# A hybrid encoder layer on 8 cores: the masks of the third dilation group as a matmul, and the denominators' logarithm in token order

**Profile.** One profiled execution on the slowest core, in us unless ns is written; L12 is line 12 of the kernel. 1 busy time (PEld: TensorE's weight loads), 2 busy tenths in 40 slices (PEclk: granted clock), 3 DMA queues, 4 the chain that ended last, 5 costly groups with the idle time before them and its releaser, 6 DMA issues.

```text
span 3922.5 us, 64917 instructions; the slowest of 8 cores (3913.1 to 3922.5 us)
## 1 busy us (share of the span) xinstructions
PE 3789.1 (97%) x23896; PEld 1914.7 (49%) x23896; DVE 1843.3 (47%) x2644; ACT 1450.1 (37%) x2401; POOL 1049.0 (27%) x1049
## 2 busy tenths in 40 slices
PE   7999999999989999999989999999999899999998
PEld 3444466644554444444434444666455544444444
DVE  3121446668884444121542214466688744532215
ACT  4101244477775222101331013444777742321012
POOL 2010224346770012000321002234476611110002
PEclk9999999999999999999999999999999999999999
DMA  6152332433434333222433214225243434332212
GB/s 138 24 83 32 88 68 47 93 88 65 72 82 95 69 78 46 37 42 37 117 103 61 38 23 115 44 58 111 62 79 60 97 75 76 67 52 39 38 23 90
DMA packets 254629, 265.74 MB, mean 68 GB/s; under 512 B 161648, under 2 KB 181360, under 8 KB 252016
## 3 DMA queue, kind: packets, MB, share of 16 engines
q0 software_dynamic: 65232, 127.00, 21.7%
q1 hardware_dynamic: 189088, 134.58, 12.3%
HBM read 318.25 MB, written 57.67 MB: 96 GB/s over the span
## 4 chain that ended last, share of the span: by engine, by line
PE 89%; DVE 4%; issue 2%; ACT 2%; DMA 1%; POOL 1%; SPq 0%; DVEq 0%; POOLq 0%; ACTq 0%
PE ps L467 89%; DVE arena L467 4%; ACT arena L467 2%; POOL arena L467 1%; DMA arena<-x 0%; DMA arena<-w1a 0%; DMA arena<-scr_v 0%; ACT L467 0%; SPq L467 0%; DVEq L466 0%; ACTq L466 0%; POOLq L484 0%; POOLq L466 0%; DVEq L484 0%; SPq L466 0%
## 5 line engine op out<-in xcount | busy, mean ns | idle before, releaser
L467 PE MATMUL ps<-arena 128*128 128x512 bf16 (+6 forms) x23896 | 3789.1, 319 | 124.3 <-DVE arena L467 75.6
L467 PEld LDWEIGHTS ps<-arena 128*128 128x128 bf16 x23896 | 1914.7, 99 | 1998.5 <-issue 248.2
L467 ACT ACTIVATE arena<-ps 128x512 bf16<-128x512 f32 (+6 forms) x1347 | 815.9, 638 | 1694.4 <-PE ps L467 1668.7
L467 DVE TENSOR_TENSOR arena<-ps,arena 128x512 f32<-128x512 f32 (+4 forms) x936 | 736.3, 799 | 1422.2 <-PE ps L467 1351.8
L467 POOL TENSOR_TENSOR arena<-arena 128x512 f32<-128x512 bf16 (+4 forms) x592 | 805.6, 1376 | 764.8 <-ACT arena L467 359.4
L467 ACT ACTIVATE arena<-arena 128x512 f32<-128x512 f32 (+5 forms) x719 | 429.9, 614 | 342.1 <-DVE arena L467 303.6
L467 DVE SCALAR_TENSOR_TENSOR arena<-ps,arena 128x512 f32<-128x512 f32 (+3 forms) x496 | 343.6, 700 | 373.7 <-PE ps L467 349.9
L467 DVE TENSOR_TENSOR arena<-arena 128x512 bf16<-128x512 f32 (+4 forms) x432 | 372.3, 873 | 51.7 <-ACT arena L467 12.0
L467 ACT ACTIVATE arena<-ps,arena 128x512 f32<-128x512 f32 (+2 forms) x256 | 160.5, 647 | 347.9 <-PE ps L467 343.2
L467 DVE SCALAR_TENSOR_TENSOR arena<-arena 128x512 bf16<-128x512 f32 (+3 forms) x304 | 229.9, 820 | 43.6 <-ACT arena L467 37.3
L467 POOL DMA_DIRECT2D arena<-wst x120 | 68.2, 568 | 517.9 <-PE ps L467 512.1
(11 more groups left out here) (16 smaller groups left out, 33.6 us busy)
## 6 DMA issues: line engine op xcount, KB each, us to landing
arena<-wst POOLq DMA_DIRECT2D x120, 256.0 KB, 4.4
arena<-w1a POOLq DMA_DIRECT2D x88, 256.0 KB, 5.0
arena<-w2a POOLq DMA_DIRECT2D x88, 256.0 KB, 4.6
arena<-x SPq DMA_DIRECT2D x32, 512.0 KB, 6.7
scr_x<-arena SPq DMA_DIRECT2D x8, 2048.0 KB, 11.0
arena<-scr_x SPq DMA_DIRECT2D x32, 512.0 KB, 9.1
out<-arena SPq DMA_DIRECT2D x28, 512.0 KB, 4.2
scr_v<-arena SPq DMA_DIRECT2D x48, 256.0 KB, 2.9
```

The lines of the kernel that those rows point to most:

```text
L467: ins = getattr(eng, rec.name)(**rec.kwargs)
```

**Old kernel.**

| | us |
|---|---|
| median of 3 runs (lowest to highest) | 3931.39 (3927.96 to 3935.42) |
| profiled execution, its own time | 3924.01 |
| span of its slowest core (all cores: 3913.1 to 3922.5) | 3922.5 |
| TensorE matmul, busy | 3789.1 (97%) |
| VectorE, busy | 1843.3 (47%) |
| ScalarE, busy | 1450.1 (37%) |
| GpSimd, busy | 1049.0 (27%) |
| TensorE idle, ended by VectorE | 75.6 |

**Computes.**

```python
def banded_attention(q, k, v, radius):      # once per residue class of the dilation
    ...
    s = jnp.einsum('...nqd,...nkd->...nqk', qb, kw).astype(jnp.float32)
    ...
    valid = ((jnp.abs(qpos[:, :, None] - kpos[:, None, :]) <= radius)
             & (kpos[:, None, :] >= 0) & (kpos[:, None, :] < n))
    s = jnp.where(valid, s, NEG)
    m = jnp.max(s, axis=-1, keepdims=True)
    p = jnp.exp(s - m)
    l = jnp.sum(p, axis=-1)
    out = jnp.einsum('...nqk,...nkd->...nqd', p.astype(v.dtype), vw).astype(jnp.float32) / l[..., None]
    lse = m[..., 0] + jnp.log(l)
    ...
def dilated_attention(q, k, v):
    ...
    alpha = jax.nn.softmax(jnp.stack(lses, axis=0), axis=0)
    out = jnp.sum(alpha[..., None] * jnp.stack(outs, axis=0), axis=0)
```

**Patch.** The masks of the third group become 0 and -30000 in place of 1 and 0, and are added to the scores by a matmul with the identity ahead of the unit's 16 score matmuls; the multiply after the exponential goes. The logarithm of the denominators reads its PSUM bank with a stride and writes in token order, so that the last multiply has one strided operand in place of two. The scheduler's estimates change too: the share added to a VectorE operation with two operands in SBUF during attention (`S.shared`, 300) is scaled by 1.7 where all are 16 bit and by 0.9 elsewhere, a VectorE operation that has two strided operands with one in PSUM costs 360 more, and a GpSimd operation with two operands 150 more during attention, with 430 in place of 500 for a stride.

```diff
@@ _cost
             if len(tens) == 2 and not psum:
-                rec.cost = rec.cost * 1.1 + self.shared
+                rec.cost = rec.cost * 1.1 + self.shared * (1.7 if all16 else 0.9)
+            if psum and len(tens) == 2 and all(v.ap[-1][0] > 1 for v in tens):
+                rec.cost += 360.0
             rec.lat = 180.0
         else:
             rec.cost = 200.0 + nin * 2.05 if len(tens) == 2 else 200.0 + nin * 1.0
+            if self.shared and len(tens) == 2 and nin >= 512:
+                rec.cost += 150.0
             if any(v.ap[-1][0] > 1 for v in tens):
-                rec.cost += 500.0
+                rec.cost += 430.0
@@ host_consts
-        m2.append(np.tile((np.abs(A - bq) <= 64).astype(np.float32), (1, 16)))
+        m2.append(np.tile(np.where(np.abs(A - bq) <= 64, 0.0, NEGM).astype(np.float32), (1, 16)))
@@ qk
-                    add = moff == 1024
+                    add = moff >= 1024
                     if add:
                         S.pe.matmul(out=bank(bk), lhsT=ident_b, rhs=amask[:, moff:moff + 512], start=True, stop=False,
                                     skip_group_check=True)
@@ pv
-                        S.act.activation(out=r1[a0:a0 + 64, :], in_=ps[d0:d0 + 64, bk, :], func=AF.Ln)
+                        S.act.activation(out=r1[a0:a0 + 64, :].rearrange("p (i r) -> p i r", r=4),
+                                         in_=ps[d0:d0 + 64, bk, :].rearrange("p (r i) -> p i r", r=4), func=AF.Ln)
                         S.act.activation(out=r1[a0:a0 + 64, :], in_=r1[a0:a0 + 64, :], func=AF.Exp, scale=-1.0)
                         yt = ytr.next() if p < 3 else ya3[:, w_ * 512:(w_ + 1) * 512]
                         S.dve.tensor_tensor(out=yt[a0:a0 + 64, :].rearrange("p (i r) -> p i r", r=4),
                                             in0=ps[a0:a0 + 64, bk, :].rearrange("p (r i) -> p i r", r=4),
-                                            in1=r1[a0:a0 + 64, :].rearrange("p (r i) -> p i r", r=4), op=ALU.mult)
+                                            in1=r1[a0:a0 + 64, :].rearrange("p (i r) -> p i r", r=4), op=ALU.mult)
```

**Effect.** The edit saved 0.79% of the run time.

The change makes the kernel faster: the ratio is 0.9921 (95% interval 0.9903 to 0.9938), 31 us less, so 3899.7 us (three runs of 3896.9 to 3900.7) against 3930.3 (five of 3926.3 to 3935.4). All ratios and times compared in this document leave out executions in which the four cores of one die ran at a clearly lower clock and the kernel took 1.5% longer or more. The median of the eight cores' spans in the profiled executions falls from 3918.6 to 3892.4 us, 26 us; in the two later series of runs the kernel before took 3924 us, so the gain may be nearer to 26 us than to 31. The stretch from the first to the last matmul of attention becomes 11 us shorter in the first sequence (425.1 to 413.7) and 18 us in the second (428.3 to 410.4). The rest of the execution became 4 us longer, and the time that it lost to a lower clock rose from 15.5 to 19.9 us.

A forecast was written before the change was run, and what follows sets the result against it. TensorE was taken to set attention's time, with VectorE's work paid where TensorE waits for it. Mask matmuls of +13.8 us less some 26 us returned gave -12 us: 3919 us, range 3903 to 3936 us.

The forecast's parts named there:

- The price on TensorE: In attention, 64 added mask matmuls of 512 columns at 0.215 us each put 13.8 us on the path.
- The durations on VectorE: In attention, a unit's last multiply falls from 1.046 to about 0.684 us; the logarithm, on ScalarE, keeps 0.591 us.
- the forecast 95: VectorE's work in attention falls by 72 + 23 = 95 us, from mask multiplies removed and last multiplies shortened.
- the 26 us that TensorE was to get back: TensorE's idle time in attention, mostly behind VectorE, gives back 12 to 14 us per sequence, some 26 us in all.
- Load or chain?: Whether TensorE's waits in attention come from VectorE's load, as the 26 us gain assumes, or from latency of chains.
- counter-case: In attention, waits are chain latency and only move to ScalarE; added matmuls stay in full: about 3945 us; chance slower 0.16.
- plus or minus 6 us: The scheduler's changed estimates re-order the engines' programs during attention, counted as plus or minus 6 us.

**Why the direction was right and the size was wrong.**

The forecast was 3919 us, 12 us less, with a range down to 3903; the ratio measured is 0.9921, 31 us less, and the time of 3899.7 us lies below the range. The main cause of the outcome is the one forecast: 64 bf16 mask multiplies of 1.1 us and 0.36 us of each of 64 closing multiplies (the last of a block, with the reciprocal of the denominators) leave VectorE, and TensorE waits less for it: all its waits in attention fell from 66.7 to 36.9 us. With these two changes of operations and nothing else, the kernel took 0.9933 of the time before; with the scheduler's new estimates and nothing else, 1.0021.

**The price on TensorE was right.** Forecast: 64 mask matmuls at 0.215 us, 13.8 us, all paid. The matmul time of the third group's scores, masks included, rose by 14.5 us, and a second mask matmul in each of the 64 units took another 13.4 us, with the waits unchanged; the kernel with the second one took 9 us more than without.

**The durations on VectorE were right.** The closing multiply was forecast at 0.684 us from another fp32 form that reads PSUM, and took 0.685; the logarithm with its strided PSUM read stayed at 591 ns. VectorE's whole busy time fell by 66 us though (median of the cores, 1842.7 to 1776.6), and not by the forecast 95. The removed work itself had measured 94 us. Two other forms with both operands in SBUF took 15 us longer than before: the first group's mask multiplies (115 to 120 us) and the additions of the rotary step (97 to 107 us). Most of the rest is that records of neighbouring instructions overlap, so a removed one frees less busy time than its own duration. With the scheduler's old estimates the additions stayed at 96 us and the fall was 78 us. How long a mask multiply takes depends on GpSimd. In the kernel before, a mask multiply of the third group took 0.42 us on the mean where no GpSimd operation overlapped it (18 of 64 on one core) and 1.79 us where one did for nine tenths of its time (25 of 64). The Trainium skill (SBUF — State Buffer, "Who interferes with whom") says that a VectorE instruction with two SBUF inputs contends with a GpSimd instruction that reads SBUF; the trace agrees, with 0.41 us and 3.56 us of the same form within 5 us.

**The term that failed is the 26 us that TensorE was to get back.** It was made from TensorE's idle time alone, and it was too small. TensorE's stretch of attention became 30.5 us shorter (854.0 to 823.5 us, both sequences) although the masks added some 14 us, so 44 us came back. The idle time gave 30 us of them, near the forecast. Missing was a second gain of 13 us: matmul time in attention was 635.1 us before and 635.5 after, though the masks were added, so the other matmuls went through faster. The starts of the matmuls show two parts of it:

- About 7 us were waits too. The record of a 512-column matmul lasts 0.381 us on the mean, while a filled stretch starts one every 0.215 us, so the first 0.16 us or so of a wait hide under the record of the matmul ahead. The number of matmuls ahead of a wait (at full clock) fell from 115 to 70, and what they took beyond the usual distance fell from 18.6 to 11.4 us.
Over the whole execution the loss stayed the same (29.5 and 29.4 us), because it rose by 4 us outside attention, where no operation was changed; why it rose there is open.

**Load or chain?** The forecast named both, and its strongest counter-case was that the waits were latency of chains. Load is a large part: putting the 64 multiplies back where nothing reads their output took 18.7 us of span (13 us of time) from a gain of 29.6 us of span, with the third group's value matmuls (`pv`, behind the mask in the kernel before) still free (0.3 us of wait). What came back were waits of the next pair's rotary matmuls, which share only VectorE with the masks. The scheduler also moved 292 of 23954 matmuls in that kernel, so its figure is load and new order together. The chain part is there too: the value matmuls' own wait behind the mask, 13.6 us, is gone in every kernel without the multiply in their way. The two can't be split more finely here, since one wait turns into another: with the masks alone changed, 6.6 us came back ahead of the next block's first value matmuls, and with the logarithm alone, 5.9 us came back behind the masks. Together they gave 29.6 us of span, the parts alone 17.1 and 8.7.

**The counter-case** (waits move to ScalarE, masks in full, 3945 us) failed in its first half: from 800 to 1200 us TensorE's wait behind ScalarE did not grow (5.5 us before, 4.8 after, median of the cores), while that behind VectorE went from 28.6 to 17.8 us. Its second half, the masks paid, held.

**The scheduler's estimates** were counted as plus or minus 6 us. Alone they cost 0.21% (0.07 to 0.34), 8 us, and 4 us of span; on top of the operations a cost of their own is not shown (0.8 us in attention). Most of them are nearer to the mean durations of the rows, yet the order that came out was no better: from 800 to 1200 us TensorE waited 27.4 us for VectorE with them and 28.6 without, and 8.0 us for ScalarE in place of 5.5 (medians of the cores). Why was not tried.

**What to carry to other kernels.**

Where TensorE runs at 90% and waits for VectorE, a matmul in place of a VectorE pass is paid nearly in full but can return more than its price: the masks alone cost 13.8 us and returned some 31, the 17 us of span that they gave included. Read the pass at its duration under GpSimd's load, not at its best. Count what comes back in three terms: the idle time, the head of each wait that hides under the record of the matmul ahead (0.16 us each here), and the clock that recovers with them. A granted clock of 0.95 to 0.98 in the stretch is the sign of the last. A static schedule's estimates should be tried alone, apart from a change of operations, because better means need not give a better order. An edit of an operation also re-orders such a schedule, so compare the orders before a difference is put down to the operation alone.

**What was not expected of the hardware.**

- The bf16 multiply of 128x512 takes 0.42 us alone and up to 3.56 us beside two-operand work of GpSimd.
- A Ln activation of 64x512 that reads PSUM with a stride of 128 fp32 elements takes 591 ns, the same as a contiguous one; VectorE's multiply with one strided operand in PSUM takes 685 ns, and with a second strided fp32 operand in SBUF 1041 ns.
- With fewer waits, matmul time in attention fell by 13 us beside the added masks: 5.5 us of it are the clock, and 7 us are waits that lie under the records of the matmuls ahead.
